# A decoder layer's attention stage: the selected branch's gate and softmax total moved into the turned merge gate, and its blocks turned first

**Profiler page.** One profiled execution on the slowest core, in us unless ns is written; L12 is line 12 of the kernel. 1 busy time (PEld: TensorE's weight loads), 2 busy tenths in 40 slices (PEclk: granted clock), 3 DMA queues, 4 the chain that ended last, 5 costly groups with the idle time before them and its releaser, 6 DMA issues.

```text
span 512.3 us, 7079 instructions; the slowest of 8 cores (509.2 to 512.3 us)
## 1 busy us (share of the span) xinstructions
PE 500.2 (98%) x2592; PEld 426.3 (83%) x2592; DVE 354.8 (69%) x527; ACT 316.3 (62%) x490; POOL 56.8 (11%) x73
## 2 busy tenths in 40 slices
PE   8999999999999999999899999999999999999997
PEld 7788788898899888998788888888876888888876
DVE  2811744357844644234899999999999798788897
ACT  3771543346734300135898888888687876766785
POOL 0003300200021000003323310411010000000001
PEclk9899999999899999999999999999999888888899
DMA  7995000386991511023432136925359999999911
GB/s 178 339 329 187 2 1 1 112 296 203 272 302 67 155 41 42 1 70 94 153 145 103 43 125 185 327 94 148 122 171 327 346 339 312 343 339 328 325 44 42
DMA packets 27811, 90.35 MB, mean 176 GB/s; under 512 B 3872, under 2 KB 4512, under 8 KB 27680
## 3 DMA queue, kind: packets, MB, share of 16 engines
q1 hardware_dynamic: 27632, 89.88, 53.9%
q10 hardware_dynamic: 144, 0.00, 0.0%
HBM read 89.35 MB, written 0.52 MB: 175 GB/s over the span
## 4 chain that ended last, share of the span: by engine, by line
PE 77%; DVE 11%; ACT 5%; issue 3%; DMA 2%; POOL 1%; SPq 0%; DVEq 0%; ACTq 0%; POOLq 0%
PE ps L315 23%; PE ps L317 22%; PE ps L316 22%; DVE w_lo L304 3%; PE ps L1432 3%; DVE probs_t_lo L1367 2%; DMA x_turned<-in_x_t 2%; DVE probs L1354 2%; PE ps L1445 1%; PE ps L1444 1%; PE ps L1096 1%; ACT w_hi L296 1%; DVE probs L1362 1%; ACT probs_t_hi L1314 1%; ACT probs L1302 1%
## 5 line engine op out<-in xcount | busy, mean ns | idle before, releaser
L304 DVE TENSOR_TENSOR w_lo<-stage,w_hi 128x1024 fp32r<-128x1024 f32 (+2 forms) x147 | 177.5, 1229 | 33.3 <-ACT w_hi L296 32.3
L296 ACT ACTIVATE w_hi<-stage 128x1024 fp32r<-128x1024 f32 (+2 forms) x147 | 151.0, 1039 | 75.6 <-PE ps L317 64.8
L315 PE MATMUL ps<-w_hi,h_hi 128*128 128x512 f32 (+2 forms) x152 | 57.1, 376 | 0.6 <-DVE h_lo L511 0.6
L316 PE MATMUL ps<-w_lo,h_hi 128*128 128x512 f32 (+2 forms) x152 | 56.6, 372 | 0.0
L317 PE MATMUL ps<-w_hi,h_lo 128*128 128x512 f32 (+2 forms) x152 | 56.6, 372 | 0.0
L315 PE MATMUL ps<-w_hi,own_t_hi 128*128 128x512 f32 (+1 forms) x128 | 52.3, 409 | 0.7 <-DVE own_t_lo L1579 0.3
L317 PE MATMUL ps<-w_hi,own_t_lo 128*128 128x512 f32 (+1 forms) x128 | 51.6, 403 | 0.0
L316 PE MATMUL ps<-w_lo,own_t_hi 128*128 128x512 f32 (+1 forms) x128 | 51.5, 402 | 0.0
L1314 ACT ACTIVATE probs_t_hi<-ps 128x512 fp32r<-128x512 f32 x56 | 32.5, 595 | 14.7 <-PE ps L1445 10.0
L1367 DVE TENSOR_TENSOR probs_t_lo<-ps,probs_t_hi 128x512 fp32r<-128x512 f32 x56 | 37.1, 683 | 1.5 <-ACT probs_t_hi L1314 1.3
L1302 ACT ACTIVATE probs<-probs,least 128x640 f32<-128x640 f32 (+2 forms) x48 | 36.8, 770 | 1.4 <-DVE least L1354 1.4
(11 more groups left out here) (232 smaller groups left out, 995.8 us busy)
## 6 DMA issues: line engine op xcount, KB each, us to landing
stage<-in_weights SPq DMA_DIRECT2D x139, 512.0 KB, 13.7
x_rows<-in_x SPq DMA_DIRECT2D x8, 512.0 KB, 14.0
x_turned<-in_x_t SPq DMA_DIRECT2D x7, 512.0 KB, 12.6
stage<-in_weights SPq DMA_DIRECT2D x4, 304.0 KB, 4.7
w1k<-in_w_k SPq DMA_DIRECT2D x1, 1152.0 KB, 9.6
stage<-in_weights SPq DMA_DIRECT2D x2, 384.0 KB, 8.0
x_turned<-in_x_t SPq DMA_DIRECT2D x2, 256.0 KB, 4.9
stage<-in_weights SPq DMA_DIRECT2D x2, 256.0 KB, 6.3
```

Of the source, the lines that this page charges most:

```text
L296: self.nc.scalar.activation(self.hi[u % self.PAIRS][:, 0:self.U.width(u)], self.stage(u), ACT.Copy)\
L304: self.nc.vector.tensor_tensor(self.lo[u % self.PAIRS][:, 0:w], self.stage(u), self.hi[u % self.PAIRS][:, 0:w].bitcast(F32), ALU.subtract)\
L315: nc.tensor.matmul(out, a[0], b[0], start=start, stop=False)
L316: nc.tensor.matmul(out, a[0], b[1], start=False, stop=False)
```

**Timings so far.**

| what | value |
|---|---|
| median of 3 runs | 500.81 us |
| the three runs | 498.75, 500.81, 517.79 us |
| the profiled execution: span of its slowest core | 512.3 us |
| the profiled execution: spans of its 8 cores | 509.2 to 512.3 us |
| TensorE (PE) busy over the span | 500.2 us, 98% |
| VectorE (DVE) busy | 354.8 us, 69% |
| ScalarE (ACT) busy | 316.3 us, 62% |
| GpSimd (POOL) busy | 56.8 us, 11% |
| mean granted clock of TensorE, by core | 0.951 to 0.955 |

**Computes.**

```python
# three softmaxes of a head: compressed keys, selected blocks, sliding window
o_c = einsum(p_c, v_cmp); o_s = einsum(p_s, v_s); o_w = einsum(p_w, v_w)
nsa = gf[0] * o_c + gf[1] * o_s + gf[2] * o_w       # gf: sigmoid, one per row, branch and head
g_a, g_b = split(sigmoid(m_g), 2)                   # one per row and channel
mix = (g_a * ret + g_b * nsa) @ w_out
```

**Patch.** The probabilities of the selected branch are turned and multiplied unscaled. Their factor, the head's gate over its total, is multiplied into the merge gate g_b of that head's channels, before that gate is turned; GpSimd does the first half of it and VectorE the second. The window and compressed weights are divided by the same factor: they carry gate ratio times selected total over their own total. A gate of the selected branch is held at 1e-20 or more. The scores of the selected branch are made first in a round (S0 and S1 are now the selected ones, S2 and S3 the window's), and its blocks are turned first. The window's scaling moves from ScalarE (Z) to VectorE (z), and the orders of all engines change with it.

```diff
-BLOCKS = [(WIN, b, E_WIN + b * P) for b in range(WT)] + [(CMP, 0, E_CMP)] + [(SEL, b, E_SEL + b * P) for b in range(NT)]
+BLOCKS = [(SEL, b, E_SEL + b * P) for b in range(NT)] + [(WIN, b, E_WIN + b * P) for b in range(WT)] + [(CMP, 0, E_CMP)]
...
-SCORES = [(0, WIN), (1, WIN), (0, SEL), (1, SEL)]
...
+SCORES = [(0, SEL), (1, SEL), (0, WIN), (1, WIN)]
+LEAST_GATE = 1e-20
+PE_FIRST = "u0 S2 u1 S3 S0 u2 S1".split()
+DVE_FIRST = "B2 B3 B0 w0 B1 w1".split()
+ACT_FIRST = "w0 X2 X3 w1 X0 e2 X1".split()
+PE_ROUND = "S0 t0 t1 u0 S1 t2 a0 t3 a1 S2 t4 a2 u1 a3 t5 a4 t6 S3 u2 a5 a6".split()
+DVE_ROUND = "B0 l0 l1 z0 z1 B1 l2 l3 B2 l4 w0 l5 l6 B3 w1 w2 g0".split()
+ACT_ROUND = "h0 h1 X0 w0 h2 e0 h3 X1 h4 w1 w2 h5 e1 h6 X2 X3 f0 e2".split()
...
-PE_LAST = "t0 t1 r0 t2 a0 i0 t3 a1 t4 a2 t5 a3 p0 t6 a4 p1 a5 p2 a6 p3".split()
-DVE_LAST = "y0 l0 g6 y1 l1 l2 m0 l3 n0 l4 m1 l5 l6 n1 v1 g7 m2 n2".split()
-ACT_LAST = "f6 h0 X3 h1 h2 h3 o0 h4 h5 h6 o1 v1 f7 v2 o2".split()
+PE_LAST = "t0 r0 t1 t2 a0 i0 a1 t3 a2 t4 a3 t5 a4 t6 p0 a5 a6 p1 p2 p3".split()
+DVE_LAST = "k5 l0 g6 l1 z0 z1 l2 m0 l3 l4 n0 m1 l5 l6 v1 n1 g7 m2 n2".split()
+ACT_LAST = "X3 h0 f6 h1 h2 h3 h4 o0 h5 h6 o1 v1 f7 v2 o2".split()
...
+        zeta = AT["consts"] + 0.625
+        self.ratio, self.unit = K.place("gate_ratio", [P, 2, NH], F32, zeta), K.place("nsa_scale", [P, NH], F32, zeta + 1 / 8)
+        self.lift = K.place("branch_lift", [P, 2, 2, 2], F32, zeta + 3 / 16)
...
+    def scale_gate(self, engine, ops, n):
+        half = n % 2
+        heads = slice(half * NH // 2, (half + 1) * NH // 2)
+        sig = self.sig[:, MB, halves[half]].rearrange("p (h d) -> p h d", d=DV)
+        engine.wait_ge(self.sig_made, n + 1)
+        engine.wait_ge(self.unit_made, heads.stop // 2)
+        ops.tensor_tensor(sig, sig, self.unit[:, heads].unsqueeze(2).to_broadcast([P, NH // 2, DV]), ALU.mult).then_inc(self.sig_scaled[half], 1)
...
+        sel_gate, inverse = self.gates[:, SEL, :], K.power[:, 8:12].rearrange("p (b h) -> p b h", h=2)
+        nc.gpsimd.tensor_scalar(sel_gate, sel_gate, LEAST_GATE, None, ALU.max).then_inc(self.ratio_made, 1)
+        pool.wait_ge(self.ratio_made, 1)
+        eight = lambda t: t.rearrange("p (a h) -> p a h", a=2)
+        nc.gpsimd.tensor_tensor(eight(self.unit[:]), eight(sel_gate), K.power[:, 8:16].unsqueeze(1).to_broadcast([P, 2, 8]), ALU.pow)\
+            .then_inc(self.ratio_made, 1)
+        pool.wait_ge(self.ratio_made, 2)
+        nc.gpsimd.tensor_tensor(self.ratio[:], self.gates[:, CMP::2, :], self.unit[:].unsqueeze(1).to_broadcast([P, 2, NH]), ALU.mult)\
+            .then_inc(self.ratio_made, 1)
+        pool.wait_ge(self.ratio_made, 3)
...
-            slot = pair % 2
+            slot, heads = pair % 2, slice(2 * pair, 2 * pair + 2)
             for n in range(len(GATES)):
                 if pair == GATE_ROUND[n] + 1:
                     sigmoid(n)
+                    if n // 2 == MB:
+                        self.scale_gate(pool, nc.gpsimd, n)
+            pool.wait_ge(self.e_sel, 2 * pair + 2)
+            nc.gpsimd.tensor_tensor(self.inv[:, slot, SEL, :], self.total[:, slot, SEL, :], K.power[:, 8:10], ALU.pow).then_inc(self.i_sel, 1)
+            nc.gpsimd.tensor_tensor(self.lift[:, slot, :, :], self.ratio[:, :, heads],
+                                    self.total[:, slot, SEL, :].unsqueeze(1).to_broadcast([P, 2, 2]), ALU.mult).then_inc(self.lifted, 1)
+            pool.wait_ge(self.i_sel, pair + 1)
+            nc.gpsimd.tensor_tensor(self.unit[:, heads], self.inv[:, slot, SEL, :], sel_gate[:, heads], ALU.mult).then_inc(self.unit_made, 1)
+            if pair == PAIRS - 1:
+                sigmoid(len(GATES) - 1)
             pool.wait_ge(self.e_win, 2 * pair + 2)
-            nc.gpsimd.tensor_tensor(slots(self.inv, slot), slots(self.total, slot),
-                                    K.power[:, 8:12].rearrange("p (b h) -> p b h", h=2), ALU.pow).then_inc(self.i_win, 1)
+            nc.gpsimd.tensor_tensor(slots(self.inv, slot), slots(self.total, slot), inverse, ALU.pow).then_inc(self.i_win, 1)
             pool.wait_ge(self.i_win, pair + 1)
-            nc.gpsimd.tensor_tensor(slots(self.weight, slot), slots(self.inv, slot),
-                                    self.gates[:, CMP::2, 2 * pair:2 * pair + 2], ALU.mult).then_inc(self.w_win, 1)
+            pool.wait_ge(self.lifted, pair + 1)
+            nc.gpsimd.tensor_tensor(slots(self.weight, slot), slots(self.inv, slot), self.lift[:, slot, :, :], ALU.mult).then_inc(self.w_win, 1)
             pool.wait_ge(self.w_win, pair + 1)
...
-        sigmoid(len(GATES) - 1)
...
-            elif step == "Z":
-                act.wait_ge(self.w_win, pair + 1)
-                win = e[:, n, E_WIN:E_WIN + WKEYS]
-                nc.scalar.activation(win, win, ACT.Copy, scale=self.weight[:, slot, WIN, n:n + 1]).then_inc(self.c_win, 1)
...
-            elif step == "y":
-                dve.wait_ge(self.e_sel, 2 * pair + n + 1)
-                nc.vector.reciprocal(self.inv[:, slot, SEL, n:n + 1], self.total[:, slot, SEL, n:n + 1]).then_inc(self.i_sel, 1)
-                dve.wait_ge(self.i_sel, 2 * pair + n + 1)
-                sel = e[:, n, E_SEL:E_SEL + SEQ]
-                nc.vector.tensor_scalar(sel, sel, self.inv[:, slot, SEL, n:n + 1],
-                                        self.gates[:, SEL, 2 * pair + n:2 * pair + n + 1], ALU.mult, ALU.mult).then_inc(self.c_sel, 1)
+            elif step == "z":
+                dve.wait_ge(self.w_win, pair + 1)
+                win = e[:, n, E_WIN:E_WIN + WKEYS]
+                nc.vector.tensor_scalar(win, win, self.weight[:, slot, WIN, n:n + 1], None, ALU.mult).then_inc(self.c_win, 1)
+            elif step == "k":
+                self.scale_gate(dve, nc.vector, n)
...
                 if SEL in new:
-                    pe.wait_ge(self.c_sel, 2 * pair + 2)
+                    pe.wait_ge(self.e_sel, 2 * pair + 2)
...
                 if step == "i":
-                    pe.wait_ge(self.sig_made, len(GATES))
+                    pe.wait_ge(self.sig_scaled[0], 1)
+                    pe.wait_ge(self.sig_scaled[1], 1)
```

More of the change, by code:

```diff
@@ L1189, in __init__ @@
         self.i_win, self.w_win, self.i_sel = sem("win_inv"), sem("win_weights"), sem("sel_inv")
-        self.c_win, self.c_cmp, self.c_sel = sem("win_scaled"), sem("cmp_scaled"), sem("sel_scaled")
+        self.c_win, self.c_cmp = sem("win_scaled"), sem("cmp_scaled")
+        self.ratio_made, self.unit_made, self.sig_scaled = sem("gate_ratio_made"), sem("nsa_scale_made"), (sem("gate_scaled0"), sem("gate_scaled1"))
+        self.lifted = sem("branch_lifted")
         self.turned, self.high, self.low, K.added = sem("turned_p"), sem("turned_high"), sem("turned_low"), sem("values_added")
```

**Estimate beforehand.** The prediction took the attention stage's eight rounds to be bound by TensorE, with VectorE close behind. Its sum was 500.8 - 3.9 = 496.9, say 497.0 us, with 492.5 to 501.5 in 8 of 10 cases.

**Effect.** Run time went up by 1.5%.

| | kernel before | changed kernel |
|---|---|---|
| median | 499.23 us (5 runs) | 508.91 us (5 runs) |
| lowest | 498.75 us | 506.21 us |
| ratio, with its 95% interval | 1 | 1.0149 (1.0122 to 1.0175) |
| TensorE's granted clock in the profiled run | 0.951 to 0.955 | 0.992 to 0.997 |

The changed kernel is 1.5% slower, some 7.4 us. In one of the five runs of the kernel before (517.79 us) and in two of the changed one (524.79 and 524.74 us) the cores of one die ran at a lower clock; the ratios here are those of the other runs, which is why this one is not 508.91 over 499.23. The profiled execution of the kernel before had TensorE at a granted clock of 0.81 from 405 to 480 us, that is behind the attention stage, where the changed kernel had 1.00; the spans of these two profiles (512.3 and 504.4 us) are therefore not compared, only their attention stages, which start at full clock in both.

The account below looks back on a forecast made before the run.

Parts of the forecast that it names:

- TensorE binds, and VectorE's queue delays some rounds.: Attention stage's eight rounds: some run at TensorE's own pace, others are delayed by VectorE's queue; VectorE busy 14.04 of 15 us.
- If every round went at 15.37, two in three win 0.83 us; 3.9 us in all.: Attention stage: rounds averaging 16.20 us fall to TensorE's own pace of 15.37; 0.55 x 7 = 3.9 us gained.
- The window scaling on VectorE costs 8.5 us.: Attention stage: window scaling moved to VectorE, estimated by width at 640/1024 of 853 ns, 16 times, 8.5 us.
- GpSimd is idle most of a round, so its small operations don't matter.: Each round: GpSimd, mostly idle, gets three small operations a pair, the costliest a power like one of 1012 ns.
- The way to the other side: Seven rounds: late window weights hold up VectorE's scaling and low parts, 1.5 us each, about 511.5 us; over 2% slower: 0.03.
- In the last round about even, the tail isn't touched.: Last round: gate's turn waits for a sigmoid and one VectorE scaling, against two 1024-column scalings before; about even, tail untouched.

**Why the prediction was wrong.**

The forecast was 497.0 us (492.5 to 501.5); 508.9 us was measured, ratio 1.0149 (1.0122 to 1.0175), a loss of some 7.4 us where a gain of 3.9 was forecast.

The main cause is a collision between VectorE and GpSimd. The window scaling that came to VectorE reads SBUF (the cores' on-chip memory) and writes SBUF, and in the new order it lies at the start of a round, where GpSimd multiplies the retention row by the gates (products of 1024 columns, 2.4 us each). There two scalings took 4.74 us instead of 1.01, TensorE stood 3.14 us for the low parts behind them, and its clock fell to the lower level, its matmuls 0.43 us apart instead of 0.23. That round took 19.9 us; with the products cut to 8 columns, which spoils the result and keeps all else, it took 15.1. On the one core whose clock stayed at 1.00 it took 18.4, so about 3.3 us are the stand's and 1.5 the clock's. With the products cut the changed kernel gained 1.2%, 6.0 us (5.7 from mark to mark in the trace); with the products kept and only held back until the scalings are done it came to 1.0021 (1.0004 to 1.0039) of the kernel before, the same 5.7 us shorter in the trace; with the scaling back on ScalarE, to 1.0065 (1.0035 to 1.0095). The page "SBUF — State Buffer" of the Trainium skill, in "SBUF: two separate sides", says that VectorE and GpSimd share one pair of SBUF ports as an exclusive lock, held for a whole instruction, and names as the VectorE operations that need it those in a two-port mode and, beside a GpSimd operation that reads SBUF, those with two SBUF inputs. By that rule the trace agrees: the longest scaling took 2.66 us, a product of 2.44 and little more, while the bias and low parts, whose one tensor comes from PSUM, kept their times beside the same products (1.22 and 0.69 us in the run that holds the products back). No trace names the mode that the scaling ran in.

Point by point:

- *"TensorE binds, and VectorE's queue delays some rounds."* The first half holds: rounds without a disturbance take 15.1 to 15.4 us before and after (the seventh 16.7 to 16.8 in both), although VectorE's busy time in 15 us fell from 14.04 to 13.31. The second does not, as it was meant: with the products cut the kernel before runs four rounds in a row at 15.2 to 15.4 us, with TensorE busy throughout, and VectorE still has 14.35 to 14.56 us of work in each. It delays a round only where GpSimd's products delay it.
- *"If every round went at 15.37, two in three win 0.83 us; 3.9 us in all."* This is the step that failed: the long rounds were put down to VectorE's load, which the change lightens. The forecast took two rounds of 32.41 us together as 16.20 each, and that was about right: from burst to burst of TensorE's transposes they took 16.46 and 15.94. But the excess came from GpSimd. Two low parts of weights, two SBUF inputs each, took 4.76 us instead of 2.36 beside a product of GpSimd, TensorE stood 0.70 us for the low parts behind them, and with the products cut the same two rounds took 15.37 and 15.38 us. The other long round of the kernel before, the third, is the one with the two other products: 16.34 us by the same bursts, 15.38 with them cut. The kernel before thus paid for the same collision: with its products cut it ran at 0.9942 (0.9923 to 0.9961) of its time, 2.9 us less. Relieving VectorE could not win this; moving its work against GpSimd's made it larger.
- *"The window scaling on VectorE costs 8.5 us."* It took 14.9 us; most of the 16 took 0.55 us, near the forecast 0.53, and those beside a product up to 2.66.
- *"GpSimd is idle most of a round, so its small operations don't matter."* Its idle time was the wrong thing to look at: what counts is what VectorE does while GpSimd is not idle. The small operations cost TensorE no wait that shows, though seven of the eight powers took 1.4 to 1.8 us instead of 1.0.
- *"The way to the other side: the window weights come late from GpSimd and VectorE stands at the scaling with the low parts behind it, 1.5 us a round, about 511.5 us."* (The sum is 511.3.) VectorE did stand there with the low parts behind it, but not for the weights: they were ready when it came to it. The long stands lay in the third and the sixth round, 3.7 and 1.6 us, not in every round 1.5. That the measured time lies near this number is chance.
- *"In the last round about even, the tail isn't touched."* Missed by 1.6 to 1.8 us: the eighth round and what follows took 12.70 + 11.0 us against 12.05 + 9.8 to 10.0, by core. The new list of VectorE's operations has the low part of a weight unit ahead of a low part of the mix that TensorE waits for; with these two exchanged, 1.2 us came back in the trace and the ratio was 1.0098 (1.0068 to 1.0127).
- Not thought of at all: the first round. Its scores still go window, window, selected, selected, and the second now begins with a selected one, which must wait until VectorE has emptied the same banks, 1.56 us. From 247 to 255 us the mean granted clock of the slowest core was 0.79. The start of the stage grew by 1.5 us, from 31.6 to 33.1. The collision has a part in it: the first round has a product too, which no run cut or held back, and the two scalings took 1.8 to 3.1 us beside it, by core. On a core that kept its full clock TensorE stood 0.95 us for the low part behind them, and that core's start took 32.3 us. How the 1.5 us divide is not shown. All this is read from traces; an order that should have avoided it waited for the split keys instead (1.97 us) and was worse, so the cost was not removed in any run.

By place, on the slowest cores of the two traces, the changed kernel lost 1.5 us at the start, 4.5 in the stage from the first mark to the last, and 1.0 behind it: 7.0 of the 7.4 us measured. The 4.5 are 5.7 that its products cost it in the stage, less 2.6 that they cost before (from mark to mark, with and without them), plus 1.4 that the new order costs without them. Those 1.4 are explained in part only, by the end of the stage.

With the products held back and the low part of the mix ahead again, the changed kernel came to 1.0004 (0.9987 to 1.0021) of the kernel before: level with it, and no gain.

**What to carry to other kernels.**

Before work moves onto VectorE, look at what GpSimd does in the same microseconds: an operation from SBUF to SBUF beside a long GpSimd operation can cost that operation's whole time, and everything behind it in VectorE's order waits too. Where rounds differ in length, find what the long ones have in common before an average is made a gain; here the long ones, the third and the fifth with the one behind it, were those with GpSimd's products, and an ordinary round already ran at TensorE's pace. Once the collision is known, one wait that shifts GpSimd's work by 2 us (here to where VectorE reads PSUM) can be enough: it gave back 5.7 us from mark to mark, and giving the scaling back to ScalarE 5.3.

**What the runs showed of the hardware.**

A stand of 3.14 us in a stage that was otherwise full cost more than itself: behind it TensorE's matmuls of 512 columns started 0.43 us apart until about 295.3 us, then 0.23 again, so the round lost 4.8 us in all (19.91 against 15.09 with the products cut). The fall does not always come: one of the eight cores had a stand of 3.11 us and kept a granted clock of 1.00 behind it, and its round lost 3.3. The page "TensorE: Matmul & The Clock Gate" of the Trainium skill gives, in "Wait — 56ns, not 53.3ns?", 426.7 ns from start to start for 512 columns at 1.2 GHz and 215.7 at 2.4; the trace agrees at the lower level and shows a little more, 0.23, at the upper. The fall at the start of the stage differed between cores of one execution, with the same instructions and the same stand of 1.6 us before it: with the scaling on ScalarE the slowest core was at the lower level from 246.8 to 252.8 us and took 35.4 us for the start, while three cores kept a clock of 1.00 and took 32.8. The two levels are thus worth up to 2.6 us there, and a start read on one core is not the kernel's.

GpSimd can be the one that waits. In the kernel before its product beside the low parts of weights took 3.26 us instead of 2.4: VectorE's first low part had begun 0.4 us ahead of it, and the second ended 1.1 us behind it, as if the three had gone one after the other. Its power of 128x4 elements took 1.01 us there and up to 1.78 in the changed kernel, where it begins while such a low part is running. This is read from traces; no run tried it.
